# One block for the four programs ahead of the merge, and two gate blocks projected in halves around the transposes

**Profiler page.** The page is one execution under the profiler, slowest core; times in us unless marked ns, Lnnn a source line. Parts: engine busy times, 40 slices in busy tenths (PEclk is TensorE's granted clock), DMA queues, the critical chain, the costliest instruction groups (busy, mean ns, idle before and its releaser), DMA issues. The chain is left out here.

```text
span 1432.1 us, 19078 instructions
## 1 busy us (share of the span) xinstructions
PE 1385.4 (97%) x7705; PEld 1156.2 (81%) x7705; DVE 898.8 (63%) x1190; ACT 645.8 (45%) x835; POOL 77.5 (5%) x71
## 2 busy tenths in 40 slices
PE   7999999999999999999999999996999999999997
PEld 5888778887888788888878889985788888877886
DVE  5510166658887576655563443348799999889574
ACT  4410222213333433333351121244688888888565
POOL 0000000000000000000000000002122222221000
PEclk9999999999999999999999999997999999999999
DMA  6200111015443621232353337314999999996231
GB/s 251 87 3 1 51 31 31 16 31 165 125 123 103 265 59 51 69 117 89 118 160 107 103 118 248 128 69 170 386 370 385 391 383 389 378 371 238 105 138 47
DMA packets 114089, 231.60 MB, mean 162 GB/s; under 512 B 13776, under 2 KB 73808, under 8 KB 99408
## 3 DMA queue, kind: packets, MB, share of 16 engines
q1 hardware_dynamic: 103456, 209.11, 41.4%
q0 software_dynamic: 9248, 16.80, 3.1%
q10 hardware_dynamic: 1296, 4.46, 0.8%
HBM read 200.97 MB, written 41.94 MB: 170 GB/s over the span
## 5 line engine op out<-in xcount | busy, mean ns | idle before, releaser
L1694 DVE TENSOR_TENSOR two_chunk_lo<-two_chunk_raw,two_hi 128x2048 fp32r<-128x2048 f32 x96 | 217.3, 2287 | 21.1 <-ACT two_hi L1690 21.1
L1690 ACT CAST two_hi<-two_chunk_raw 128x2048 fp32r<-128x2048 f32 x96 | 181.1, 1916 | 9.8 <-DMA two_chunk_raw<-w_e 9.2
L2917 PE MATMUL two_banks<-two_hi,two_xT_hi 128*128 128x512 f32 x256 | 103.2, 403 | 2.8 <-DVE two_xT_lo L2110 2.3
L2919 PE MATMUL two_banks<-two_hi,two_xT_lo 128*128 128x512 f32 x256 | 100.5, 393 | 0.0
L2918 PE MATMUL two_banks<-two_chunk_lo,two_xT_hi 128*128 128x512 f32 x256 | 100.4, 392 | 0.0
L1383 ACT CAST mix_w_hi<-mix_w_raw 128x512 fp32r<-128x512 f32 x72 | 44.7, 621 | 104.6 <-PE front_sums L1609 67.0
L466 PE MATMUL vals_sums<-vals_w_hi,mix_hT_hi 128*128 128x512 f32 x192 | 76.7, 399 | 2.2 <-DVE vals_w_lo L391 1.2
L1495 DVE TENSOR_TENSOR mix_w_lo<-mix_w_raw,mix_w_hi 128x512 fp32r<-128x512 f32 x72 | 49.6, 689 | 45.9 <-ACT mix_w_hi L1383 45.4
L2783 PE MATMUL two_banks<-mix_y_hi,mix_w_hi 128*128 128x512 f32 x192 | 74.8, 390 | 2.1 <-PEq L146 2.1
L1607 PE MATMUL front_sums<-two_T_hi,mix_w_hi 128*128 128x512 f32 x192 | 75.3, 392 | 1.2 <-issue 1.2
L468 PE MATMUL vals_sums<-vals_w_hi,mix_hT_lo 128*128 128x512 f32 x192 | 75.8, 395 | 0.0
(11 more groups left out here) (359 smaller groups left out, 3342.3 us busy)
## 6 DMA issues: line engine op xcount, KB each, us to landing
two_chunk_raw<-w_e SPq DMA_DIRECT2D x102, 1024.0 KB, 17.4
mix_w_raw<-w_in SPq DMA_DIRECT2D x44, 512.0 KB, 3.8
quarter_sums<-two_T_buf_lo SPq DMA_DIRECT2D x32, 256.0 KB, 2.5
sigs<-two_staged SPq DMA_DIRECT2D x8, 1024.0 KB, 5.0
two_sig<-sigs SPq DMA_DIRECT2D x16, 512.0 KB, 4.5
two_r<-results SPq DMA_DIRECT2D x16, 512.0 KB, 4.8
vals_w_raw<-w_in SPq DMA_DIRECT2D x12, 512.0 KB, 8.0
heads_values<-x SPq DMA_DIRECT2D x8, 512.0 KB, 10.6
```

Source lines behind the costliest of these rows:

```text
L1690: self.nc.scalar.copy(self.high(n)[:], self.raw(n)[:]).then_inc(self.hi_ok, 1)
L1694: self.nc.vector.tensor_tensor(self.low(n)[:], self.raw(n)[:], self.high(n)[:].bitcast(F32), ALU.subtract).then_inc(self.lo_ok, 1)
L2917: nc.tensor.matmul(sums, xT_hi[u][:, k, :], hi[:, cols], start=(k == 0), stop=False)
L2919: mm = nc.tensor.matmul(sums, xT_lo[u][:, k, :], hi[:, cols], start=False, stop=(k == last))
```

**Starting point.**

- time, median of 3 runs: 1434.91 us (1433.55 to 1435.89)
- profiled execution, span: 1432.1 us
- PE busy: 1385.4 us, 97%
- PE weight load busy: 1156.2 us, 81%
- DVE busy: 898.8 us, 63%
- ACT busy: 645.8 us, 45%
- DMA, mean of the span: 162 GB/s

**Task.**

```python
h = rmsnorm(x, mix_norm)
hq, hf, hi, hg, rq, rk, rv, rg, ga, gb = split(h @ w_in)
# HGRN2, 4 heads, chunks of 64, a decayed state per head
ya = rmsnorm(scan_hgrn(silu(hq), f(hf), hi), hg_norm) * silu(hg)     # 4 heads x 128
# retention, 4 heads, chunks of 128, rotary on q and k
yb = rmsnorm(scan_retention(rotary(rq), rotary(rk), rv), ret_norm) * silu(rg)   # 4 heads x 256
merged = sigmoid(ga) * (ya @ w_branch_a) + sigmoid(gb) * (yb @ w_branch_b)
x = x + merged @ w_out
# then the experts, the embedding and the final norm
```

**Modification.** All four programs now add their instructions to one block, opened ahead of them, so that there is no barrier between them. Where one program's data or buffers need it, waits on semaphores stand instead. The first Silu of the gates is taken by ScalarE inside the last retention head, between the second and third output copy. The projections of gate blocks 2 and 3 are each split in two halves of 512 columns; the first half goes ahead of the transposes of block 0 (or 1), the second behind them. The Silu of block 3 goes to the `staged` buffer and not to `silu`, and so no longer waits for the product of the block before.

```diff
             return b * TT + t
+
+        kept["vals_full"] = full
 
...
         SU = 15
+        kept["hgrn_out_ok"], kept["hgrn_stored"] = out_ok, out_stored
         kv = [[pairs[:, n].rearrange("p t c -> p (t c)").rearrange("p (t v) -> p t v", v=P) for n in range(2)],
               [turned[0], turned[1]]]
-        block = m.block()
+        block = kept["block"]
 
...
         def _(sp):
+            sp.wait_ge(kept["vals_full"], 3 * TT)
             sp.dma_start(masks[:], dram["hg_masks"]).then_inc(consts, 16)
...
         def _(dve):
+            dve.wait_ge(kept["vals_full"], 3 * TT)
             nc.vector.memset(scores[:], 0.0).then_inc(zeroed, 1)
...
         SU = NC - 1
-        block = m.block()
+        kept["reten_out_ok"], kept["reten_stored"] = out_ok, out_stored
+        block = kept["block"]
 
...
                 for g in range(4):
+                    if i + 1 == RET_HEADS and g == 2:
+                        for buf, stores in enumerate((2, 2, 3, 1)):
+                            act.wait_ge(T_out[buf], 16 * stores * RET_HEADS)
+                        act.wait_ge(projected, 2 * RET_HEADS - 1)
+                        nc.scalar.activation(kept["first_silu"][:], sums[:, 0].rearrange("p a b -> p (a b)"),
+                                             ACT.Silu).then_inc(kept["silu_ok"], 1)
                     act.wait_ge(out_ok, 4 * i + g + 1)
...
             to = Steps(dve, T_sum)
+            dve.wait_ge(kept["hgrn_out_ok"], 2 * HG_HEADS)
             nc.vector.memset(state[:, 0, :], 0.0).then_inc(zeroed, 1)
...
                 def keys(half):
+                    if i == 0 and half == 0:
+                        pe.wait_ge(kept["hgrn_stored"], 2 * HG_HEADS)
                     pe.wait_ge(rot_ok, 2 * i + 2)
...
                     project(1, 1, (0,))
+                    pe.wait_ge(zeroed, 1)
                 else:
...
         sq = board.at("sq_g", T_AT[4], [P, 2, HALF])
-        silu = board.at("silu_g", 200, [P, S])
+        silu = kept["first_silu"]
         S1 = board.at("S1", 204, [P, KT // 2, P])
...
         projected, scaled_ok, turned_ok = m.sem("projected"), m.sem("scaled_ok"), m.sem("turned_ok")
-        silu_ok, y_ok = m.sem("silu_ok"), m.sem("y_ok")
+        silu_ok, y_ok = kept["silu_ok"], m.sem("y_ok")
         T_in = {n: m.sem(f"T{n}_in") for n in T_AT}
...
         def silu_of(t):
-            if t < PLAIN:
+            if t < PLAIN - 1:
                 return silu[:].rearrange("p (h a b) -> p h a b", h=2, b=P)
...
             load(0)
+            sp.wait_ge(kept["reten_out_ok"], 4 * RET_HEADS)
+            sp.wait_ge(rstd_ok, 1)
             for n in T_AT:
...
                     act.wait_ge(projected, t - 1)
-                if t:
-                    act.wait_ge(y_ok, t)
+                if t == PLAIN - 1:
+                    nc.scalar.activation(staged[:, 2:4], sums[:, t % 2], ACT.Silu).then_inc(silu_ok, 1)
+                    return
+                act.wait_ge(y_ok, t)
                 nc.scalar.activation(silu[:], sums[:, t % 2].rearrange("p a b -> p (a b)"), ACT.Silu).then_inc(silu_ok, 1)
...
                     t = PLAIN + 2 * p + u
-                    if t >= PLAIN + 2:
+                    if t >= PLAIN + 1:
                         act.wait_ge(y_ok, t - 1)
...
 
-            gate(0)
+            act.wait_ge(kept["reten_out_ok"], 4 * RET_HEADS)
             for t in range(PLAIN - 1):
...
                     dve.wait_ge(rstd_ok, 2)
+                    dve.wait_ge(kept["reten_stored"], 4 * RET_HEADS)
                 V.tensor_tensor(block_of(values, t), block_of(values, t),
...
 
+            dve.wait_ge(rstd_ok, 1)
             scale(0)
...
             for t in range(PLAIN - 2):
+                pe.wait_ge(silu_ok, t + 1)
+                project_block(nc, pe, ring, kept, *of_ring(t + 2), sums[:, t % 2], projected, (0,))
+                if t == 0:
+                    pe.wait_ge(kept["reten_stored"], 4 * RET_HEADS)
                 turn(t)
-                pe.wait_ge(silu_ok, t + 1)
-                project_block(nc, pe, ring, kept, *of_ring(t + 2), sums[:, t % 2], projected)
+                project_block(nc, pe, ring, kept, *of_ring(t + 2), sums[:, t % 2], projected, (1,))
             for p in range(COUPLES):
...
             kept["y_hi_ok"], kept["y_lo_ok"] = nc.alloc_semaphore("y_hi_ok"), nc.alloc_semaphore("y_lo_ok")
-            kept["rstd_ok"] = mix.sem("rstd_ok")
+            kept["rstd_ok"], kept["silu_ok"] = mix.sem("rstd_ok"), mix.sem("silu_ok")
+            kept["first_silu"] = Board(nc, kept["start"]).at("silu_g", 200, [P, S])
             kept["copied"], kept["swap_ok"] = mix.sem("copied"), mix.sem("swap_ok")
             for stage in ("hgrn", "reten", "gate"):
                 kept[f"{stage}_split"] = [mix.sem(f"{stage}_split_{part}") for part in ("hi", "lo")]
             with Memory(nc, "front") as front:
+                kept["block"] = front.block()
                 kept["sums"] = front.ps("sums", [P, 2, 2, HALF])
```

More of the change, by code:

```diff
@@ L942, in _ @@
         def _(sp):
+            sp.wait_ge(kept["hgrn_out_ok"], 2 * HG_HEADS)
             for tile, name in ((cos, "cos"), (sin, "sin"), (intra, "ret_intra"), (inter, "ret_inter"),
@@ L1229, in head @@
                 output(3)
-            pe.wait_ge(zeroed, 1)
             for i in range(RET_HEADS):
```

**Estimate beforehand.** Ahead of the merge TensorE was taken to set the pace, at 97% of the span. Gains of 1.2 + 0.9 + 2.1 + 1.2 = 5.4 us, less a few tenths, gave 1429.7 us, range 1427.0 to 1432.8 us.

**Effect.** New time over old: 0.9973, so close to no change.

The changed kernel took 1431.32 us (median of 20 runs), the kernel before 1435.67 us in the same series. The ratio is 0.9973, with a 95% interval of 0.9967 to 0.998, that is 2.9 to 4.7 us less. The prediction was 1429.7 us with a range of 1427.0 to 1432.8 us.

A forecast was written before the change was run, and what follows sets the result against it.

The forecast's parts named there:

- Values to HGRN: First boundary: TensorE sits idle 1.05 us and its first matmul starts slowly; nothing read is late, so 1.2 us comes off.
- HGRN to retention: Second boundary: TensorE idles 1.35 us; projections now run on at once, but key transposes need the rotation, so 0.9 us gained.
- VectorE's chain to the rotation: First key transposes, second boundary: VectorE's own chain starts only about 0.9 us earlier, so TensorE gains that and waits the rest.
- Retention to gates: Third boundary: 2.1 us off for filling idle TensorE time, and 1.2 us for block 3's Silu no longer waiting.
- the filled gap: Last output matmul to first gate transpose: a 5.5 us half projection fills 2.2 us of idle TensorE; 2.1 us off.
- the Silu: Gates, block 3: its Silu no longer waits for y(2) and can end about when the first product does; 1.2 us off.
- Everything behind follows TensorE, so nearly all should last: After the boundaries: TensorE releases everything behind, so nearly all of 5.4 us lasts to the end, a few tenths lost.

**Why the prediction was right in direction and range, and where its sum was off.**

The main cause of the gain is the boundary between retention and the gates: from the last retention outputs to the second product of the gates (the second of the seven partial products that make two gate blocks) TensorE takes 27.70 us and not 31.57, 3.87 us less. With the barriers from values to HGRN and from HGRN to retention put back this stretch was again 27.70 us and the lead in front 3.79 us; with the first two boundaries changed and the gates left as they were it was 31.61 us and the lead 1.19 us.

**Values to HGRN, forecast 1.2 us off: right.** The step from the last value matmul to the first HGRN matmul went from 1.45 to 0.23 us, which is 1.22 us, and from there on HGRN ran as before.

**HGRN to retention, forecast 0.9 us off: wrong, it gave nothing.** The projections do follow at once, but from HGRN's first matmul to the last retention outputs it took 315.23 us before and 315.34 us after. The step that failed was that VectorE's chain to the rotation starts 0.9 us earlier and so ends 0.9 us earlier. Seen from HGRN's first matmul it did start 0.9 us earlier (its memset at 328.40 and 326.39 us, HGRN's start at 152.73 and 151.66), but then stood 4.19 us for ScalarE, and that for a store of T parts (sums of quarters of the projections' input, which retention stores for the gates): ScalarE went on 184.08 us after HGRN's start before and 184.16 us after. The exchange of halves for the rotation, the rotary tables and these stores follow one another through a DMA that was 0.8 to 1.0 busy from 326 to 336 us. The tables were issued 0.9 us earlier against HGRN's start (at 326.30 and not 328.27 us), and the store behind them let ScalarE go on no sooner. That the full DMA is the reason is read from these numbers and was not tested. By the Trainium skill (DMA: Bandwidth & Descriptors, section Issuing engines are not separate DMA queues) all transfers share the same 16 engines whoever issues them; no run here tests that, as all of these go out from SyncE.

With the part that needs the store put behind the rotation, TensorE's wait of 1.38 us was gone, and the rotation started 1.47 us earlier, then released by the tables. At the end of retention only 0.30 us of it was left, which is no more than the other traces differ by in that stretch. But that edit put its own 0.68 us ahead of the scores and sent the next weights out 5.95 us later, and TensorE lost the rest to the scores and to states that were late behind those weights. So what is shown is that one wait behind the barrier took the forecast gain; whether the first retention head could keep a gain there stays open.

**Retention to gates, forecast 2.1 us for the filled gap and 1.2 us for the Silu, 3.3 us: right in mechanism, short in size.** It gave 3.87 us. The terms were taken from the idle time in the records; taken from start to start, the last outputs to the next TensorE instruction went from 2.80 us (467.96 to 470.76) to 0.24, which is 2.56 us, and the step into the second product from 1.54 us (497.99 to 499.53) to 0.26, which is 1.28 us. With the projections made whole again behind the transposes TensorE idled 1.15 us and the stretch grew by 1.28 us; so half of the 2.56 us belongs to the halves, the other half to the barrier's going and the early Silu, which were not tried apart. The Silu of the fourth block ended at 494.60 us, 0.1 us before the second product began; the 1.28 us is put down to it by these rows, and it was not tried by itself.

**Everything behind follows TensorE, so nearly all should last: not borne out in full.** The lead in front was 4.98 us for the 5.4 us forecast. The time fell by 2.9 to 4.7 us. Of the two profiles, where only 1.6 to 1.7 us is left, most of the difference can be placed:

- 1.6 us fell behind the barrier ahead of the merge. There the granted clock was 0.50 (1.2 GHz) from about 733 to 736 us in the changed kernel, and matmuls followed each other every 0.43 us for 0.23. The idle time at this barrier is 2.11 to 2.12 us in all eight traces, and the clock fell there in four: two of the three with the old gates and two of the five with the new. Nothing ties it to the change; that it fell in the one profile and not in the other is chance as far as these traces show. (The Trainium skill, TensorE: Matmul & The Clock Gate, section Wait — 56ns, not 53.3ns?, gives 426.7 ns from start to start for 512 columns at 1.2 GHz; these rows agree, with 0.43 us.)
- 1.7 us fell in the experts, 310.0 us before and 311.7 us after from the third tile on. That stage loses 3 to 6 us to the stream of expert weights in every trace with full transfers, late, when the chunks loaded ahead are used up. With half the bytes of those weights left out it lost nothing, and both kernels took 306.5 us.

In these two profiles the arrival by itself did not bring on the second loss. The stream came forward with TensorE: the load of the twelfth chunk, the first that waits for a buffer to come free, was issued 3.3 us earlier than before, and the third tile began 3.3 us earlier. From that issue to ScalarE's read of the 87th chunk it then took 268.3 us in the change and 266.3 us before. Over the six traces with full transfers this was 266.3 to 269.6 us. Nor does the loss (stretch from the third tile less 306.5 us) follow the arrival throughout: it was 3.5 us before and 5.2 us in the change, 5.8 and 5.9 us in the two kernels that reached the third tile earliest, but 2.8 us in one that was 2.2 us ahead of before at the third tile and 4.7 us in one that was 1.1 us behind. In these last two the third tile began 13 us after the twelfth chunk's load was issued, and not 11.5 as in the other four, so the stream had a longer start. What stays open is why the stream took 2.0 us longer in this trace of the change; the kernel before has only one such trace. The traces therefore show that the weights' stream can eat a lead of this size, and not what it eats on average.

**What to carry to other kernels.**

Where an engine bounds a kernel, a barrier is worth the step from start to start across it, and only if what the engine needs within the next few microseconds is not held by something that the barrier did not hold: look from the boundary to the first waits behind it, and for each at the transfers in the queue, before counting the gap as won. A test that moves one instruction also moves its store and whatever stands behind that store in the queue, so look for those before reading its time. Work that needs nothing from the new stage, such as half a projection, is the right filling for such a gap. And before carrying a lead of a few microseconds to the end, look for a later stage that runs at the rate of its transfers, since there the lead may stop counting.

**What the runs showed of the hardware that was not expected.**

A gap of the same 2.11 to 2.12 us at one barrier was followed by a half-rate clock in four of eight traces and by none in the others, at a cost of 1.5 to 1.8 us each. And with full transfers the expert stage, at a DMA share of 0.96 to 1.00, runs at 9.32 us for a tile from its fifth tile on for 177 to 214 us, and slips by 0.1 to 1.9 us per tile only from the 24th to 28th of its 32 tiles on: a stage can be close to balance between matmuls and transfers for most of its length and show the shortage only at its end, when its 11 buffers have run down (in the change ScalarE first waits for a chunk at 1207.0 us, and TensorE's tiles lengthen from 1219 us on).
